# mLSTM's head norm split over two steps: the mean square at the end of a step, root factor and gate in the next one

**Profiler page.** How to read it: one execution, slowest core, us unless ns; L and a number is a source line. 1 busy time by engine, 2 the same in 40 slices (tenths; PEclk the granted TensorE clock), 3 DMA queues, 4 the chain that set the end, 5 groups by cost and what they waited for, 6 DMA issues and landing times.

```text
span 3459.5 us, 56136 instructions; the slowest of 8 cores (3430.7 to 3459.5 us)
## 1 busy us (share of the span) xinstructions
PE 3025.8 (87%) x16476; PEld 1584.6 (46%) x16476; DVE 1970.4 (57%) x3847; ACT 1411.3 (41%) x3099; POOL 606.7 (18%) x1498
## 2 busy tenths in 40 slices
PE   2877769999989979999977878799999797999997
PEld 0333435555534435555533434355555343555553
DVE  2446555665654556666655465566657455556666
ACT  2224544333443433333532446433336343333344
POOL 1632000111103230111135210011111133011100
PEclk6889979999988889999989899899999999999998
DMA  9011330312221050220230113302302204211202
GB/s 194 8 37 63 53 51 12 47 15 42 47 38 30 1 87 2 46 46 11 47 58 9 54 44 55 55 1 47 56 14 38 35 1 76 39 29 28 47 2 105
DMA packets 38016, 144.15 MB, mean 42 GB/s; under 512 B 4312, under 2 KB 13016, under 8 KB 37720
## 3 DMA queue, kind: packets, MB, share of 16 engines
q0 software_dynamic: 18432, 97.82, 18.0%
q1 hardware_dynamic: 19136, 42.50, 3.8%
q10 hardware_dynamic: 152, 0.24, 0.0%
HBM read 217.63 MB, written 20.73 MB: 69 GB/s over the span
## 4 chain that ended last, share of the span: by engine, by line
PE 69%; DVE 11%; ACT 6%; issue 6%; POOL 3%; DMA 2%; DVEq 1%; POOLq 1%; SPq 0%; ACTq 0%
PE ps L402 49%; PE ps L753 17%; DVE arena L1175 3%; PE ps L424 1%; POOLq L1550 1%; POOL arena L1651 1%; ACT arena L817 1%; DVEq L1151 1%; POOL arena L1608 1%; DVE arena L1325 1%; ACT arena L1060 1%; DVE arena L1323 1%; DVE arena L1482 1%; DMA arena<-xin 1%; ACT L823 0%
## 5 line engine op out<-in xcount | busy, mean ns | idle before, releaser
L402 PE MATMUL ps<-arena 128*128 128x384 bf16 (+3 forms) x11184 | 2251.3, 357 | 170.6 <-POOLq L1550 55.4
L402 PEld LDWEIGHTS ps<-arena 128*128 128x128 bf16 (+1 forms) x11184 | 1098.9, 100 | 1161.4 <-issue 335.6
L753 PE MATMUL ps<-arena 128*128 128x384 bf16 (+2 forms) x3520 | 699.4, 347 | 43.7 <-DVE arena L1482 43.7
L1503 DVE SCALAR_TENSOR_TENSOR arena<-arena 128x384 f32<-128x384 f32 (+1 forms) x440 | 283.3, 644 | 560.8 <-ACT arena L912 312.8
L909 ACT ACTIVATE arena<-ps 128x384 f32<-128x384 f32 (+1 forms) x440 | 225.1, 512 | 886.0 <-PE ps L402 843.7
L753 PEld LDWEIGHTS ps<-arena 128*128 128x128 bf16 x3520 | 346.3, 99 | 340.0 <-issue 67.1
L1482 DVE TENSOR_TENSOR arena<-arena,ps 128x384 f32<-128x384 f32 (+2 forms) x640 | 355.5, 588 | 23.9 <-PE ps L753 23.8
L912 ACT ACTIVATE arena<-ps,arena 128x384 f32<-128x384 f32 (+2 forms) x440 | 308.0, 700 | 29.8 <-DVE arena L1474 28.5
L1507 DVE SCALAR_TENSOR_TENSOR arena<-arena 128x384 f32<-128x384 f32 (+1 forms) x440 | 283.1, 644 | 36.7
L1691 POOL COPY arena<-arena 128x2 f32<-128x2 f32 x352 | 64.9, 184 | 1302.3 <-ACT arena L909 1302.3
L1474 DVE TENSOR_TENSOR arena<-arena,ps 128x384 bf16<-128x384 f32 (+2 forms) x440 | 258.5, 588 | 6.1 <-ACT arena L812 6.1
(11 more groups left out here) (177 smaller groups left out, 1809.7 us busy)
## 6 DMA issues: line engine op xcount, KB each, us to landing
arena<-wall POOLq DMA_DIRECT2D x124, 768.0 KB, 11.2
arena<-sc SPq DMA_DIRECT2D x16, 516.0 KB, 4.0
oc_s<-arena SPq DMA_DIRECT2D x16, 516.0 KB, 2.7
arena<-xin SPq DMA_DIRECT2D x3, 1536.0 KB, 20.5
yout<-arena SPq DMA_DIRECT2D x3, 1536.0 KB
arena<-xin SPq DMA_DIRECT2D x1, 2048.0 KB, 13.7
yout<-arena SPq DMA_DIRECT2D x1, 2048.0 KB
arena<-xin SPq DMA_DIRECT2D x1, 1792.0 KB, 19.9
```

Source lines behind the costliest of these rows:

```text
L402: inst = e.matmul(out, lhsT=l, rhs=r, start=(i == 0), stop=(i == len(pairs) - 1))
L753: inst = e.matmul(out, lhsT=slot(l, "ffn", fc)[:, 2048 + dc * 128:2176 + dc * 128], rhs=C.G[(5 * b + t) % 2][:, j, 0:tn], start=(j == 0), ...
L1503: e.scalar_tensor_tensor(out=T[:, 0:np_], in0=A[:, 1:1 + np_], scalar=convw[:, l, 1, fc:fc + 1], in1=T[:, 0:np_], op0=ALU.mult, op1=ALU.ad ...
```

**Starting point.**

| | before |
|---|---|
| time, median of 3 runs | 3441.01 us (3438.89 to 3666.07) |
| profiled execution, its own time | 3461.07 us |
| its span on the slowest core | 3459.5 us |
| PE busy | 3025.8 us (87%) |
| DVE busy | 1970.4 us (57%) |
| ACT busy | 1411.3 us (41%) |
| POOL busy | 606.7 us (18%) |
| granted TensorE clock, by core | 0.935 to 0.943 |
| chain that ended last | PE 69%, DVE 11%, ACT 6%, issue 6% |

**Task.**

```python
S = jnp.einsum('bhtk,bhsk->bhts', q, k) * jnp.exp(D - m_t[..., None])
a = jnp.exp(inter - m_t)
num = a[..., None] * jnp.einsum('bhtk,bhkv->bhtv', q, C) + jnp.einsum('bhts,bhsv->bhtv', S, v)
den = a * jnp.einsum('bhtk,bhk->bht', q, n) + jnp.sum(S, axis=-1)
h = num / jnp.maximum(jnp.abs(den), jnp.exp(-m_t))[..., None]
...
C_new = a_L[..., None, None] * C + jnp.einsum('bhs,bhsk,bhsv->bhkv', w_s, k, v)
...
h = rms_norm(jnp.transpose(h, (0, 2, 1, 3)), g_head.reshape(N_MHEADS, D_HV))  # per-head norm
y_b = (jax.nn.sigmoid(o.astype(f32)) * h.reshape(B, L, D_MLSTM)).astype(x.dtype)
```

**Patch.**

`head_out` is cut after the mean square. Its rest becomes `head_scale`: the wait for ScalarE's root, the product of the root with the reciprocal, and the four operations that multiply by the factor and the gate. In the loop `head_scale` of chunk c-2 is called in step c, right behind the scaling of K; `head_out` of chunk c-1 stays at the end of step c. For the sample chunk (index 16) and behind the loop both are called one after the other. ScalarE's and TensorE's programs are the same.

```diff
@@ -1311,11 +1311,11 @@
                         e.wait_ge(S.eua.sem, 32 * ev + 2 * c + 2)
                         e.tensor_tensor(out=E.C, in0=E.C, in1=mkap(E.DR, 4 * 68 + 4 * c, [128, [1, 4], [0, 129]]), op=ALU.mult).then_inc(S.ec.sem, 1)
 
-                def head_out(c, n, den, PP, SO, Y):
+                def head_out(c, n, den):
 
                     def tab(q):
                         return E.DR[0:n, q, c, :]
-                    t1, t2, rr, r3, ms, _, rs, tot = (E.po[0:n, j, :] for j in range(8))
+                    t1, t2, rr, r3, ms = (E.po[0:n, j, :] for j in range(5))
                     e.wait_ge(S.epa.sem, 36 * ev + (2 * c + 2 + min(4, (c + 1) // 2) if c < 16 else 20))
                     own()
                     e.tensor_tensor(out=t1, in0=E.den[0:n, den, :], in1=tab(1), op=ALU.mult).then_inc(S.dv.sem, S.dv.up())
@@ -1331,8 +1331,11 @@
                     e.tensor_tensor(out=r3, in0=rr, in1=rr, op=ALU.mult).then_inc(S.dv.sem, S.dv.up())
                     own()
                     e.tensor_tensor(out=ms, in0=r3, in1=E.ssq[0:n, den, :], op=ALU.mult).then_inc(S.eph.sem, 1)
-                    i = S.epr.nxt("dve")
-                    e.wait_ge(S.epr.sem, i)
+
+                def head_scale(c, n, den, PP, SO, Y):
+
+                    rr, rs, tot = (E.po[0:n, j, :] for j in (2, 6, 7))
+                    e.wait_ge(S.epr.sem, S.epr.nxt("dve"))
                     e.tensor_tensor(out=tot, in0=rr, in1=rs, op=ALU.mult).then_inc(S.dv.sem, S.dv.up())
                     own()
                     e.wait_ge(S.eso.sem, 17 * ev + (c + 2 if c < 16 else 1))
@@ -1372,6 +1375,8 @@
                             added(t - 1, dc)
 
                     k_scale(E.K[c % 2], 128, c)
+                    if c > 1:
+                        head_scale(c - 2, 128, c % 2, E.PP[c % 2], E.SO[c % 2], E.Y[c % 2]).then_inc(S.ey.sem, 1)
                     big()
                     updated(c, 0)
                     big()
@@ -1384,10 +1389,13 @@
                     if c < 8:
                         sample_updated(c)
                     if c == 8:
-                        head_out(16, 64, 2, Z.PP, Z.SO, Z.Y).then_inc(S.ey.sem, 1)
+                        head_out(16, 64, 2)
+                        head_scale(16, 64, 2, Z.PP, Z.SO, Z.Y).then_inc(S.ey.sem, 1)
                     if c > 0:
-                        head_out(c - 1, 128, (c - 1) % 2, E.PP[(c - 1) % 2], E.SO[(c - 1) % 2], E.Y[(c - 1) % 2]).then_inc(S.ey.sem, 1)
-                head_out(15, 128, 1, E.PP[1], E.SO[1], E.Y[1]).then_inc(S.ey.sem, 1)
+                        head_out(c - 1, 128, (c - 1) % 2)
+                head_scale(14, 128, 0, E.PP[0], E.SO[0], E.Y[0]).then_inc(S.ey.sem, 1)
+                head_out(15, 128, 1)
+                head_scale(15, 128, 1, E.PP[1], E.SO[1], E.Y[1]).then_inc(S.ey.sem, 1)
                 normed(gffn[:, l, :], 3, H)
                 for dc in range(8):
                     added(4, dc)
```

**After the run.** New time over old: 0.9969, so close to no change.

| | before | after |
|---|---|---|
| time, median of 10 runs each | 3442.82 us | 3432.14 us |
| lowest run | 3438.89 us | 3430.05 us |
| ratio, 95% interval | | 0.9969 (0.9957 to 0.9981) |
| span of the slowest core, profiled execution | 3459.5 us | 3428.5 us |
| layer 0's mLSTM stage, mean of 8 cores | 274.8 us | 267.0 us |

What follows compares the result with a forecast made beforehand. The prediction took TensorE to bound the kernel, standing still for VectorE in the mLSTM steps. Shorter waits (14 us) and less slow clock (7 us) made about 21 us less: 3420 us, range 3400 to 3441 us.

Steps and rivals of the forecast that it cites:

- 1.74 us of a stall of 2.94 us are gained: TensorE's idle time at K's transposes and the state's update: 2.94 us, of which ScalarE's evictions let about 1.74 be gained.
- The share gained in that step, 0.6, holds for all 23.6 us of waits and makes 14 us: TensorE's 11 waits for K's scaling, both even layers: 0.6 of their 23.6 us is gained, 14 us.
- 7 us of slow clock saved: TensorE's matmuls behind the stalls: shorter stalls keep the clock up, 1.2 us for 6 of 11 waits, 7 us.
- VectorE idles behind K's scaling, so the moved work should fit: VectorE between K's scaling and the state's update: it idles there, so the moved 2.25 us should fit.
- The way to a slower end, moved work that delays scores and output (3465 us): Moved operations, about 1.7 us, ahead of state additions in 28 steps: delaying scores and output by half gives about 3465 us.

**Why the prediction was right in direction and wrong in size.**

The forecast was 21 us less (14 us from shorter waits and 7 us from a faster clock behind them), and 10.7 us were measured (ratio 0.9969, 0.9957 to 0.9981). The direction and the way to the gain held; the size was off by a factor of two.

**The main cause of the gain** is what the prediction named. VectorE's scaling of K no longer stands behind the wait for ScalarE's root, the factor and the gate, so TensorE's transposes of K, which need the scaled K, no longer wait for it. That wait, 26.1 us over both layers on core 0 (23.6 us on core 5, the one that the prediction used), is gone.

**The main cause of its small size** is a second chain that the change leaves alone. ScalarE's program holds the root ahead of the evictions of the previous chunk's output from PSUM, and the root needs VectorE's mean square. So these evictions start at the mean square, as before. The transposes of K need the first half's eviction, because they use its PSUM bank. Each half's eviction ends in squares of the output, and the transposes' wait for these squares rose from 11.1 to 28.2 us on core 0, so that the whole wait fell from 37.2 to 28.2 us only. That this chain was the limit was shown by moving ScalarE's root behind the evictions, on top of the change: the wait for the squares went to nothing, the two mLSTM stages became another 31.6 us shorter, and the time was 0.9892 (0.9835 to 0.9950) of the kernel before. Moving the transposes to another bank alone made the stages 2.1 us shorter, and the state's update, which comes behind the transposes, inherited the wait (10.1 to 24.0 us).

Where the gain came from, as means of the 8 cores: of the 11.5 us by which the two stages became shorter, the transposes' waits gave 7.2 us, the update took 2.7 us back, the other waits of TensorE gave 1.9 us, and 5.1 us are time in which TensorE works.

The steps of the prediction:

- **In one step (step 12 of layer 0), 1.74 us of a stall of 2.94 us are gained: nearly right.** The prediction saw that the update needs ScalarE's evictions, but not that the transposes themselves need the first of them. After the change the transposes still idle 1.03 us and the update behind them 0.31, so 1.60 us of the stall are gained. The step, from transposes to transposes, went from 16.2 to 14.8 us.
- **The share gained in that step, 0.6, holds for all 23.6 us of waits and makes 14 us: the step that failed.** The waits on K's scaling, 11 over both layers, are not alike. One of them, in step 9 of layer 0, is 7.45 us, a third of the sum, as this row of the timeline of the kernel before shows (core 5):

```profile
384.06 0.58 PE L602 MATMUL ps<-arena 128*128 128x128 bf16 x4 [7.45 <-DVE arena L1295]
```

  Step 8 ends in two head norms, the sample's and chunk 7's. The sample's norm stays whole in the change, and chunk 7's mean square comes after it; ScalarE's evictions then come after chunk 7's root. After the change the same transposes waited 6.20 us, now for the squares, and the step became 1.2 us shorter (18.9 to 17.7). In the seven steps of layer 0 in which the transposes had waited for K's scaling (15.9 us), they waited 9.2 us for the squares afterwards (1.04 + 6.20 + 1.03 + 0.30 + 0.67), a gain of 0.4 and not 0.6. In place of 14 us the transposes gained 7.2 us on average over the cores (9.0 on core 0), and the update's own waits grew by 2.7 us (on core 0 its wait for the squares by 2.2).
- **7 us of slow clock saved: somewhat too much, at most about 5.** In step 12 it came as forecast: four matmuls of 384 columns took 0.81 us and no longer 1.49, and from the transposes to the scores behind them it was 2.87 us and no longer 4.07, 1.2 us less. Over both stages TensorE's working time fell by 5.1 us. That all of it is the clock isn't shown: the mean granted clock went from 0.897 to 0.905 in layer 0 and stayed at 0.896 in layer 2. The matmuls of the large products went from 389.6 to 383.5 ns and from 388.5 to 386.9 ns.
- **VectorE idles behind K's scaling, so the moved work should fit: right.** In step 12 VectorE still idled 0.64 us ahead of the next addition, and the scores' waits stayed as they were (3.9 us before, 4.1 after). Calling the same work behind the first addition to the state, in 10 of 14 steps, made the stages 17.8 us longer, so the place mattered.
- **The way to a slower end, moved work that delays scores and output (3465 us): did not happen** where the change puts the work.

Left open: ScalarE's root was moved only together with the change. What it would bring without it was not tried. The ratios of the other bank (0.9983, 0.9934 to 1.0032) and of the later gate (1.0019, 0.9943 to 1.0096) are too wide to stand alone; what is said of them rests on stages and waits of one profiled execution each.

**What to carry to other kernels.**

When a wait names one releaser, look for the other engines whose work ends just before it: that work is what the wait turns into once the first is gone. Here, in step 12 of layer 0 before the change, TensorE's transposes of K were released by VectorE and started at 428.48 us, while ScalarE's evictions, which the transposes and the update behind them also need, ended at 428.32 us: the stall of 2.94 us could shrink only as far as the evictions allowed. When an operation is cut so that its second half can come later, look also at the engine that works between the halves: as long as that engine waits at the old place in its program, everything behind it waits too. Here ScalarE stood 161.0 us in front of the root before the change and 161.5 us after it. And weigh a sum of waits by its single entries: one of 7.45 us out of 23.6 does not follow the rule of a 2.94.

**What the runs showed of the hardware.**

An operation of VectorE on 128x4 values took 0.16 us here, but in steps 1 to 7 one of them took twelve times that. The timeline of the kernel after, core 5:

```profile
351.40 1.91 POOL L1646 TENSOR_TENSOR arena<-arena 128x1032 f32<-128x1032 f32 x1 [10.37 <-DVE arena L1358]
351.44 1.89 DVE L1323 SCALAR_TENSOR_TENSOR arena<-arena 128x4 f32<-128x4 f32 x1
```

VectorE's operation with two inputs from SBUF, started 0.04 us behind a GpSimd operation that reads SBUF, ends with it. It has 17 calls in a stage; on core 0 of the kernel before, they took 14.9 us where 17 x 0.164 would be 2.8. It lies ahead of the mean square, so it holds up ScalarE's root and VectorE's next scaling of K in those steps, before and after the change. The Trainium skill, page "SBUF — State Buffer", section "Who interferes with whom", says that a VectorE instruction with two SBUF inputs contends with a GpSimd instruction that reads SBUF, because its second input comes through the shared read interface, and that the shared port pair is an exclusive lock. The trace agrees: the operation started behind GpSimd's took 1.89 us, beside GpSimd's 1.91, and ended 0.02 us after it.
